# A weight's low half in ff1: from a GpSimd subtraction to a ScalarE negation and an accumulating DMA

**Profiler page.** How to read it: one execution, slowest core, us unless ns; L and a number is a source line. 1 busy time by engine, 2 the same in 40 slices (tenths; PEclk the granted TensorE clock), 3 DMA queues, 4 the chain that set the end, 5 groups by cost and what they waited for, 6 DMA issues and landing times.

```text
span 2029.2 us, 25410 instructions
## 1 busy us (share of the span) xinstructions
PE 2022.2 (100%) x10270; PEld 1659.3 (82%) x10270; DVE 993.0 (49%) x1502; ACT 795.4 (39%) x1144; POOL 870.7 (43%) x357
## 2 busy tenths in 40 slices
PE   9999999999999999999999999999999999999999
PEld 7888888888888888888888888888877778888887
DVE  4688888634221314434463242454377746334142
ACT  6455556534222224512432222246377743223222
POOL 4334443644444444444444444453422234444444
PEclk9999999999999999999999999999999999999999
DMA  5222222442333332323333333333311123323323
GB/s 179 83 84 74 84 84 84 130 134 94 104 94 104 94 94 94 104 94 91 96 94 104 94 94 104 94 115 93 96 61 57 59 76 94 104 91 98 100 93 114
DMA packets 55270, 194.38 MB, mean 96 GB/s; under 512 B 6129, under 2 KB 6641, under 8 KB 55153
## 3 DMA queue, kind: packets, MB, share of 16 engines
q1 hardware_dynamic: 55152, 192.75, 30.6%
HBM read 190.62 MB, written 2.10 MB: 95 GB/s over the span
## 4 chain that ended last, share of the span: by engine, by line
PE 98%; DVE 1%; DMA 0%; SPq 0%; issue 0%; ACT 0%; DVEq 0%
PE ps L1399 30%; PE ps L1400 30%; PE ps L1401 30%; PE ps L1766 1%; PE ps L1732 1%; PE ps L1757 1%; PE ps L1689 1%; PE ps L1691 1%; PE ps L1690 1%; PE ps L1539 1%; PE ps L1407 0%; PE ps L1437 0%; PE ps L1561 0%; DMA w_raw<-in_panels 0%; PE ps L1563 0%; PE ps L1548 0%
## 5 line engine op out<-in xcount | busy, mean ns | idle before, releaser
L355 POOL TENSOR_TENSOR w_lo<-w_raw,w_hi 128x1024 fp32r<-128x1024 f32 x353 | 870.5, 2469 | 1146.5 <-ACT w_hi L374 1118.8
L1399 PE MATMUL ps<-a_hi,w_hi 128*128 128x512 f32 x1472 | 580.9, 395 | 0.3 <-DVE x L848 0.2
L1401 PE MATMUL ps<-a_hi,w_lo 128*128 128x512 f32 x1472 | 573.6, 390 | 0.0
L1400 PE MATMUL ps<-a_lo,w_hi 128*128 128x512 f32 x1472 | 573.3, 389 | 0.0
L374 ACT CAST w_hi<-w_raw 128x1024 fp32r<-128x1024 f32 x353 | 366.0, 1041 | 326.2 <-PE ps L1401 289.5
L1399 PE MATMUL ps<-b_hi,w_hi 128*128 128x512 f32 x1176 | 458.5, 390 | 0.3 <-DVE x L848 0.2
L1401 PE MATMUL ps<-b_hi,w_lo 128*128 128x512 f32 x1176 | 457.6, 389 | 0.0
L1400 PE MATMUL ps<-b_lo,w_hi 128*128 128x512 f32 x1176 | 457.5, 389 | 0.0
L814 DVE TENSOR_TENSOR arena<-ps,inv_rms 128x512 f32<-128x512 f32 x200 | 138.0, 690 | 407.8 <-PE ps L1401 384.4
L1399 PEld LDWEIGHTS ps<-a_hi,w_hi 128*128 128x128 f32 x1472 | 276.3, 188 | 60.5 <-issue 2.8
L1400 PEld LDWEIGHTS ps<-a_lo,w_hi 128*128 128x128 f32 x1472 | 276.4, 188 | 58.1 <-issue 2.2
(11 more groups left out here) (208 smaller groups left out, 1622.7 us busy)
## 6 DMA issues: line engine op xcount, KB each, us to landing
w_raw<-in_panels SPq DMA_DIRECT2D x353, 512.0 KB, 3.5
x<-in_xT SPq DMA_DIRECT2D x16, 256.0 KB, 2.9
outT<-x SPq DMA_DIRECT2D x7, 256.0 KB, 3.8
consts<-in_const SPq DMA_DIRECT2D x1, 528.5 KB, 8.0
arena<-in_rows SPq DMA_DIRECT2D x1, 256.0 KB, 4.5
arena<-in_ws SPq DMA_DIRECT2D x1, 256.0 KB, 5.0
outT<-x SPq DMA_DIRECT2D x2, 128.0 KB, 1.8
consts<-in_late SPq DMA_DIRECT2D x1, 168.0 KB, 2.7
```

Source lines behind the costliest of these rows:

```text
L355: nc.gpsimd.tensor_tensor(w_lo[:, p % RING, :], w_raw[:, p % RING, :], w_hi[:, p % RING, :].bitcast(F), ALU.subtract).then_inc(w_low, 1)
L1399: nc.tensor.matmul(o, wh, hi[:, kt, :], start=(kt == 0), stop=False)
L1400: nc.tensor.matmul(o, wh, lo[:, kt, :], start=False, stop=False)
L1401: ins = nc.tensor.matmul(o, wl, hi[:, kt, :], start=False, stop=(kt == tiles - 1))
```

**Old kernel.**

- median time: 2031.26 us (2 runs, 2031.04 to 2031.48)
- span of the profiled execution: 2029.2 us
- TensorE busy: 2022.2 us, 100% of the span, 10270 matmuls
- TensorE's mean granted clock: 1.000
- VectorE busy: 993.0 us, 49%
- ScalarE busy: 795.4 us, 39%
- GpSimd busy: 870.7 us, 43%; of these the 353 subtractions 870.5 us
- chain of waits that ended last: PE 98%, DVE 1%
- DMA of SyncE's queue: 192.75 MB, 30.6% of the 16 engines' span

**Computes.**

```python
def first_block(x, w_in, ..., norm_ffn, w_ff1, w_ff2, final_norm):
    ...
    h = rmsnorm(x, norm_ffn[l])
    x = x + jnp.square(jax.nn.relu(h @ w_ff1[l])) @ w_ff2[l]     # 1024 -> 4096 -> 1024
    return rmsnorm(x, final_norm)
```

**Patch.** For the panels of ff1 ScalarE, after it has written `w_hi`, writes its negative into `w_lo`. GpSimd waits for that and begins a DMA that adds `w_raw` to `w_lo` in place. TensorE, and SyncE's next load into the slot, wait for this DMA's semaphore (one for each slot, 16 per transfer). All other panels are subtracted by GpSimd as before.

```diff
+ADDED = [p for p in range(N_PANELS) if ORDER[p][0] == "ff1"]
+
+def subtracted(p):
+    return sum(1 for i in range(p + 1) if ORDER[i][0] != "ff1")
+
+def added(p):
+    return sum(1 for i in ADDED if i <= p and i % RING == p % RING)
...
+        w_minus = sem("w_minus")
+        w_added = [sem(f"w_added{i}") for i in range(RING)]
...
+        def wait_low(eng, p):
+            if p in ADDED:
+                eng.wait_ge(w_added[p % RING], 16 * added(p))
+            else:
+                eng.wait_ge(w_low, subtracted(p))
...
             def load(p):
                 if p >= RING:
-                    sp.wait_ge(w_low, p - RING + 1)
+                    wait_low(sp, p - RING)
                 sp.dma_start(w_raw[:, p % RING, :], panels[p]).then_inc(w_in[p % RING], 16)
...
             def low(p):
+                if p in ADDED:
+                    pool.wait_ge(w_minus, ADDED.index(p) + 1)
+                    nc.gpsimd.dma_start(w_lo[:, p % RING, :].bitcast(F), w_raw[:, p % RING, :],
+                                        accum_op=ALU.add).then_inc(w_added[p % RING], 16)
+                    return
                 pool.wait_ge(w_high, p + 1)
...
             def high(p):
                 nc.scalar.copy(w_hi[:, p % RING, :], w_raw[:, p % RING, :]).then_inc(w_high, 1)
+                if p in ADDED:
+                    act.wait_ge(w_high, p + 1)
+                    nc.scalar.activation(w_lo[:, p % RING, :], w_hi[:, p % RING, :].bitcast(F), ACT.Copy,
+                                         scale=-1.0).then_inc(w_minus, 1)
...
             def product(p, hi, lo, tiles=DT, ready=None, done=None, part=None, free=None):
                 if part[0] == 0:
-                    pe.wait_ge(w_low, p + 1)
+                    wait_low(pe, p)
...
             def values(m):
-                pe.wait_ge(w_low, p + 1)
+                wait_low(pe, p)
```

**Effect.** Run time went up by 0.86%.

| | before | after |
|---|---|---|
| median time | 2031.26 us | 2048.59 us (2048.11 to 2049.07, 2 runs) |
| ratio, 95% interval | | 1.0086 (1.007 to 1.0103): clear of noise, within 2% |
| span of the profiled execution | 2029.2 us | 2047.3 us |
| GpSimd subtractions | 353 | 289 (717.2 us), and 64 transfers begun by GpSimd |

What follows compares the result with a forecast made beforehand. The prediction took TensorE to bound ff1 at 5.44 us per panel, with nothing gained from the removed subtraction, nothing lost in up and down panels and perhaps 2 us lost in the last ones. It expected 2034 us, range 2029 to 2090.

Steps and rivals of the forecast that it cites:

- TensorE is the bound and the removed subtraction gives it nothing: In ff1, TensorE carries 98% of the chain of waits; removing GpSimd's 2.40 us subtraction of 64 panels gives it nothing back.
- how long a panel's transfer may take: In ff1, from the negation's end to the low half's need: about 6.6 us up, 8.6 us down, 5.2 us last eight.
- a landing of about 6 us: Each ff1 accumulating transfer: 3.5 us plain landing, 1.7 us for a second stream, under 1 us for GpSimd's descriptors.
- up and down panels hide it, and the last panels lose perhaps 2 us in all: In ff1, the transfer fits the time available in up and down panels; the last eight lose perhaps 2 us together.
- close to full but enough: Load of the 16 DMA engines per ff1 panel: 1.7 + 3.4 of 5.44 us, claimed to suffice.
- The way to the other side: Accumulating transfers at a third of plain rate or less land after 9 to 10 us; near 2105 us; slower given 28%.

**Why the prediction was right in its range and missed the size.**

The kernel went from 2031.26 to 2048.59 us, 0.9% slower. Main cause: TensorE, which ran ff1 without a gap, now waits for low halves that land late, because each accumulating transfer runs beside a panel load and is stretched by it. 13 of 64 panels were late in the profiled execution, by 18.6 us together, which with 0.5 us gained at ff1's start is the 18.1 us between the two spans. With each transfer begun 1.1 us earlier the kernel took 2036.05 us; with each begun 1.1 us later, 2058.35 us; with transfers in the 24 down panels alone, 2032.32 us against 2030.85 us of the kernel before, within its interval of no change; with the panel loads of ff1 cut from 512 to 64 KB, 2034.88 us.

The prediction's sum gave 3 us more than before, and 17 us came. The time is in its range because the range reaches to 2090 us, which no term of the sum accounts for.

- Right: that TensorE is the bound and the removed subtraction gives it nothing. Panels that are in time took 5.44 us before and after.
- Near, but too long where it counts: how long a panel's transfer may take. The prediction had 6.6 us when the cast falls in an up panel, 8.6 us in a down panel and 5.2 us in the last eight. Measured from GpSimd's start to the first weight load that needs the low half: 6.0, 8.0 and, in two of the last eight, 5.4 and 5.5 us. GpSimd began the transfer 0.30 us after the negation's end, where it had begun its subtraction 0.08 us after the cast, and that weight load was due 0.42 us before VectorE read the product before it (614.04 against 614.46 us), from which the prediction had counted.
- Right by its number, not by its reason: a landing of about 6 us. The prediction added 1.7 us for a second stream to the 3.5 us of a plain load, and up to 1 us for GpSimd. Measured, the transfer lands in 4.5 us when the panel load beside it has only 64 KB; the remaining 1.5 us of the median of 6.0 us is the load of 512 KB beside it. The Trainium skill ("DMA: Bandwidth & Descriptors", section "Anatomy of one DMA — SWDGE (gpsimd) path") has a fit for a plain transfer begun by GpSimd, about 2.0 us plus the bytes over 436e3 per us, so an estimate of 3.2 us for these 512 KB; the accumulating one took 4.5 us here, 0.86 us of it GpSimd's own instruction, and the measurement decides.
- Wrong, and the step that failed: "up and down panels hide it, and the last panels lose perhaps 2 us in all". It set a single landing time against a room that it took 0.6 us too long. The landings scatter from 4.5 to 8.7 us with 6.0 us in the middle; where the room is 6.0 us, each landing in the upper half of this scatter is late, unless a late panel before it has held TensorE back and so given it time. The up panels, put at nothing, lost 14.3 us, and the last eight, put at 2 us, lost 4.2 us. One of the nine up panels was late without a long landing: the fourth of ff1, whose transfer landed in 4.5 us but began only at 496.16 us, because ScalarE's casts stood behind the norm's root at the start of the stage. It lost 0.84 us; the prediction had no term for the stage's start.
- The scatter was foreseeable from the semaphores. SyncE's load into a slot waits for the addition of that slot; the addition lands 6 us after it began, and the next one begins after 5.44 us. So load and addition run side by side in almost every panel. The prediction did add up the load of the 16 DMA engines, 5.1 of 5.44 us, and called it "close to full but enough". That holds for the throughput: measured, over 538 to 581 us, they were busy 0.87 of the time (0.32 before, in a stretch of down panels). It missed that two transfers at once stretch each other, and so the landing. With the 64 KB loads that share fell to 0.57 and the landings of 581 to 624 us lay between 4.5 and 5.3 us. The Trainium skill ("DMA: Bandwidth & Descriptors", section "Queues, rings and completion order") says that each DMA engine takes turns between the queues that have work for it, a packet at a time; the stretched landings agree with that.
- Not in the sum: the clock. In two late panels TensorE idled for 1.97 and 2.33 us and then ran at a granted clock of 0.50 for a few us. Those two lost 8.1 us, 4.6 us by their late first matmuls and 3.5 us behind them, nearly all of it slow matmuls. The Trainium skill ("TensorE: Matmul & The Clock Gate", section "Part 1: The HAM clock gate (the "warmup" mystery)") tells of the two rates, 1.2 and 2.4 GHz, and that idling leads to the lower one; the trace agrees, with matmuls 0.43 us apart against 0.23 us.
- The way to the other side, a transfer of 9 to 10 us as a rule and a time near 2105 us, did not come about: the longest of 64 took 8.7 us.

**What to carry to other kernels.**

Moving work off an engine that isn't the bound gains nothing, and if its replacement has a longer latency it can only spend slack: compare the room from the last release to the need with the tail of the latency, not with its middle. Before giving a DMA to a chain with a deadline, ask which other DMA the same semaphores will start beside it. Where such a chain must stay, start it as early as its inputs allow: here reading the raw weight instead of the rounded one took 1.1 us out of the chain and gave back about 13 of the 17 us (2048.59 to 2036.05 us).

**What the runs showed of the hardware.**

- An accumulating transfer of 512 KB within SBUF, begun by GpSimd, took 4.5 us from GpSimd's instruction to landing when little ran beside it, and 4.5 to 8.7 us beside panel loads of 512 KB. In 538 to 581 us eight of them held the 16 DMA engines for 55.6% of the time, or 3.0 us each (0.556 x 43 / 8); by the same reckoning eight plain panel loads at 30.6% took 1.6 us each.
- GpSimd was held 0.86 us per such transfer, against 2.40 us for the subtraction.
- TensorE's granted clock stayed at 1.00 after a wait of its weight load of 2.1 us in the kernel with small loads (1.72 us without a matmul), and fell to 0.50 after such waits of 2.39 and 2.8 us in the changed kernel (1.97 and 2.33 us without a matmul). How the two cases differ beyond these waits was not tried.
